# The last two experts of a mixture-of-experts layer, interleaved at half an expert's down projection

**Profile.** The page is one execution under the profiler, slowest core; times in us unless marked ns, Lnnn a source line. Parts: engine busy times, 40 slices in busy tenths (PEclk is TensorE's granted clock), DMA queues, the critical chain, the costliest instruction groups (busy, mean ns, idle before and its releaser), DMA issues.

```text
span 1139.0 us, 15369 instructions
## 1 busy us (share of the span) xinstructions
PE 1094.0 (96%) x6391; PEld 482.5 (42%) x6391; DVE 271.8 (24%) x701; ACT 154.9 (14%) x326; POOL 8.3 (1%) x20
## 2 busy tenths in 40 slices
PE   9999999999999999999999989999899998999996
PEld 7788885533333333333333333333333333333332
DVE  1698842451111111111111111111111111111101
ACT  3453441400000000000000000000000000000000
POOL 1000000000000000000000000000000000000000
PEclk9999999999999999999999989999899999999998
DMA  9933199699999999999999999999999999999993
GB/s 289 332 103 111 74 307 369 247 428 425 430 425 429 427 426 428 427 428 425 428 426 428 426 428 428 426 429 425 427 426 427 429 427 426 426 430 426 429 423 128
DMA packets 54294, 432.73 MB, mean 380 GB/s; under 512 B 5139, under 2 KB 23902, under 8 KB 29262
## 3 DMA queue, kind: packets, MB, share of 16 engines
q1 hardware_dynamic: 53536, 431.04, 91.4%
q0 software_dynamic: 320, 0.43, 0.2%
q10 hardware_dynamic: 366, 0.15, 0.1%
HBM read 430.56 MB, written 1.05 MB: 379 GB/s over the span
## 4 chain that ended last, share of the span: by engine, by line
PE 84%; DMA 11%; issue 2%; DVE 1%; ACT 1%; POOL 0%; DVEq 0%; SPq 0%; ACTq 0%; POOLq 0%
PE psum L835 34%; PE psum L866 18%; DMA arena<-in_w_gate_up 11%; PE psum L631 5%; PE psum L876 4%; PE psum L804 4%; PE psum L541 4%; PE psum L857 3%; PE psum L679 2%; PE psum L706 2%; PE psum L824 2%; PE psum L850 1%; PE psum L813 1%; PE psum L514 1%; PE psum L622 1%
## 5 line engine op out<-in xcount | busy, mean ns | idle before, releaser
L835 PE MATMUL psum<-arena 128*64 128x512 f32 x2048 | 457.9, 604 | 27.5 <-issue 21.4
L835 PEld LDWEIGHTS psum<-arena 128*64 128x64 f32 x2048 | 145.8, 139 | 334.4 <-issue 320.8
L866 PE MATMUL psum<-arena 128*64 128x512 f32 x1024 | 229.0, 600 | 0.0
L1464 DVE TENSOR_SCALAR arena<-psum 128x512 f32<-128x512 f32 x32 | 22.1, 692 | 746.2 <-PE psum L835 740.4
L866 PEld LDWEIGHTS psum<-arena 128*64 128x64 f32 x1024 | 71.2, 138 | 156.3 <-issue 156.3
L1143 ACT COPY arena<-psum 128x256 f32<-128x256 f32 x32 | 11.9, 373 | 545.5 <-PE psum L813 545.5
L876 PE MATMUL psum<-arena 64*128 64x512 f32 x256 | 63.6, 615 | 0.7 <-ACT arena L1156 0.7
L631 PE MATMUL psum<-arena 128*128 128x256 f32 x256 | 59.0, 380 | 0.3 <-ACT arena L1039 0.3
L1156 ACT COPY arena<-psum 128x512 f32<-128x512 f32 x32 | 18.8, 586 | 279.7 <-PE psum L866 279.7
L631 PEld LDWEIGHTS psum<-arena 128*128 128x128 f32 x256 | 47.7, 190 | 7.3 <-ACT arena L1039 0.5
L804 PE MATMUL psum<-arena 128*128 128x64 bf16 x1488 | 48.4, 193 | 2.3
(11 more groups left out here) (222 smaller groups left out, 537.6 us busy)
## 6 DMA issues: line engine op xcount, KB each, us to landing
arena<-in_w_gate_up SPq DMA_DIRECT2D x128, 2048.0 KB, 30.5
arena<-in_w_down SPq DMA_DIRECT2D x63, 2048.0 KB, 30.0
arena<-in_w_in SPq DMA_DIRECT2D x9, 1024.0 KB, 6.2
arena<-in_w_in SPq DMA_DIRECT2D x8, 512.0 KB, 8.7
arena<-in_w_out SPq DMA_DIRECT2D x2, 2048.0 KB, 14.2
arena<-in_x SPq DMA_DIRECT2D x4, 512.0 KB, 17.3
arena<-in_w_o_mla SPq DMA_DIRECT2D x1, 2048.0 KB, 11.4
arena<-in_conv_pw_w SPq DMA_DIRECT2D x1, 2048.0 KB, 15.9
```

Of the source, the lines that this page charges most:

```text
L835: last = mm(b[64 * half:64 * half + 64, :], xe[i][:, k, :], slot_gu[slot][:, j, o + half * 512:o + half * 512 + 512], start=(k == 0 and fi ...
L866: last = mm(Y[64 * c:64 * c + 64, :], aT[:, j, 64 * h:64 * h + 64], slot_dn[slot][:, j, c * 512:(c + 1) * 512], start=False, stop=(h == DC ...
```

**Starting point.**

| what | before |
|---|---|
| median of 3 runs | 1140.44 us |
| the profiled execution's own time | 1140.91 us |
| its span in the trace | 1139.0 us |
| TensorE (PE) busy | 1094.0 us, 96% of the span |
| VectorE (DVE) busy | 271.8 us, 24% |
| ScalarE (ACT) busy | 154.9 us, 14% |
| moved by DMA | 432.73 MB, mean 380 GB/s |
| chain that ended last, by engine | PE 84%, DMA 11% |

**Reference program.**

```python
D_MODEL, N_EXPERTS, TOP_K, D_FF = 1024, 32, 4, 1024
def expert_block(args):
    xb, wb, e = args
    gu = xb @ w_gate_up[e] + b_gate_up[e]
    g, u = gu[:, :D_FF], gu[:, D_FF:]
    g = jnp.minimum(g, SWIGLU_LIMIT)
    u = jnp.clip(u, -SWIGLU_LIMIT, SWIGLU_LIMIT)
    act = (u + 1) * (g * jax.nn.sigmoid(SWIGLU_ALPHA * g))
    return (act @ w_down[e] + b_down[e]) * wb[:, None]
```

**Modification.** The order of the last eight pieces becomes: down half 0 of expert 30, the four gate and up pieces of 31, down half 1 of 30, the two down pieces of 31. TensorE uses them in that order. Expert 31's activation is transposed into bank X and its down projection is summed in bank G, as bank Y holds expert 30's sum longer; the scatter of 30 now stands between 31's down bias and its down matmuls.

```diff
@@ -144,14 +144,16 @@
 def gate_up_piece(n, c):
 
     if n == E - 1:
-        return PER * n + c
+        return PER * n - 1 + c
     return PER * n - 2 + c if n else c
 
 
 def down_piece(n, h):
 
-    if n >= E - 2:
+    if n == E - 1:
         return PER * n + 4 + h
+    if n == E - 2:
+        return PER * n + 4 + 5 * h
     return PER * n + 8 + h
 
 
@@ -843,19 +845,24 @@
                 for c in range(GC):
                     gate_up_part(i, c, pieces[c]).then_inc(S.used, 1)
 
-            def turn_act(n):
+            def turn_act(n, b=Y):
                 pe.wait_ge(S.act_ready, n + 1)
                 cols_of = a_s.rearrange("p (q j) -> p j q", j=DR)
                 for j in range(DR):
-                    last = nc.tensor.transpose(Y[:, j * P:(j + 1) * P], cols_of[:, j, :], ident)
+                    last = nc.tensor.transpose(b[:, j * P:(j + 1) * P], cols_of[:, j, :], ident)
                 last.then_inc(S.aT_done, 1)
 
-            def down(n, p, pieces, in_pieces=False):
-                pe.wait_ge(S.aT_ready, n + 1)
+            def down_bias(p, b=Y):
                 for c in range(2):
                     rows_of = slice(E * (2 + c), E * (3 + c))
-                    mm(Y[64 * c:64 * c + 64, :], pick[p][rows_of, :], biasgu[rows_of, 0:512], start=True, stop=False)
-                for h in range(DC):
+                    mm(b[64 * c:64 * c + 64, :], pick[p][rows_of, :], biasgu[rows_of, 0:512], start=True, stop=False)
+
+            def down(n, p, pieces, halves=range(DC), b=Y, in_pieces=False):
+                if 0 in halves:
+                    pe.wait_ge(S.aT_ready, n + 1)
+                    if not in_pieces:
+                        down_bias(p)
+                for h in halves:
                     slot, loads = pieces[h]
                     if h == 0 or not in_pieces:
                         pe.wait_ge(in_slot[slot], loads)
@@ -863,7 +870,7 @@
                         if h and in_pieces:
                             pe.wait_ge(in_last[j], 16)
                         for c in range(2):
-                            last = mm(Y[64 * c:64 * c + 64, :], aT[:, j, 64 * h:64 * h + 64],
+                            last = mm(b[64 * c:64 * c + 64, :], aT[:, j, 64 * h:64 * h + 64],
                                       slot_dn[slot][:, j, c * 512:(c + 1) * 512], start=False,
                                       stop=(h == DC - 1 and j == DR - 1))
                     last.then_inc(S.used, 1)
@@ -914,16 +921,18 @@
                     biases(n + 1, (u + 1) % ROUND, True)
                     scatter(n - 1, SIDE[u - 1])
             turn_act(E - 2)
-            down(E - 2, ROUND - 1, dn_of(E - 2))
+            down(E - 2, ROUND - 1, dn_of(E - 2), halves=[0])
             pe.wait_ge(S.xe_ready, E)
             for c in range(GC):
                 gate_up_part(SIDE[0], c, gu_of(E - 1)[c]).then_inc(S.used, 1)
-                if c == 0:
-                    scatter(E - 2, SIDE[-1])
                 if c == 1:
                     turn(E - 1, SIDE[0])
-            turn_act(E - 1)
-            down(E - 1, 0, dn_of(E - 1), in_pieces=True)
+            down(E - 2, ROUND - 1, dn_of(E - 2), halves=[1])
+            pe.wait_ge(S.sT_ready, E)
+            turn_act(E - 1, X)
+            down_bias(0, G)
+            scatter(E - 2, SIDE[-1])
+            down(E - 1, 0, dn_of(E - 1), b=G, in_pieces=True)
             scatter(E - 1, SIDE[0])
             pe.wait_ge(S.overflow_ready, 1)
             count = pe.value_load(ovni[0:1, :], min_val=0, max_val=EXTRA)
@@ -1146,14 +1155,14 @@
                 act.wait_ge(S.g_ready, n + 1)
                 f(sg, g_s, ACT.Sigmoid, scale=ALPHA).then_inc(S.sg_ready, 1)
 
-            def act_out(n):
+            def act_out(n, b=Y):
                 act.wait_ge(S.aT_done, n + 1)
-                nc.scalar.copy(aT, Y.rearrange("p (c s) -> p c s", c=4)).then_inc(S.aT_ready, 1)
-
-            def result_out(n, last_act=None):
+                nc.scalar.copy(aT, b.rearrange("p (c s) -> p c s", c=4)).then_inc(S.aT_ready, 1)
+
+            def result_out(n, last_act=None, b=Y):
                 if last_act is not None:
                     act.wait_ge(S.act_ready, last_act + 1)
-                nc.scalar.copy(y_s, Y).then_inc(S.y_ready, 1)
+                nc.scalar.copy(y_s, b).then_inc(S.y_ready, 1)
 
             turned_out(0, SIDE[-1])
             sigmoid(0)
@@ -1166,13 +1175,13 @@
                     act.wait_ge(S.used, PER * n + 4)
                     result_out(n - 1, n)
             act_out(E - 2)
-            act.wait_ge(S.used, PER * (E - 1))
-            result_out(E - 2, E - 2)
             turned_out(E - 1, SIDE[0])
             sigmoid(E - 1)
-            act_out(E - 1)
+            act.wait_ge(S.used, PER * E - 2)
+            result_out(E - 2, E - 1)
+            act_out(E - 1, X)
             act.wait_ge(S.used, PER * E)
-            result_out(E - 1)
+            result_out(E - 1, b=psum[:, 4, :])
             act.wait_ge(S.overflow_ready, 1)
             count = act.value_load(ovni[0:1, :], min_val=0, max_val=EXTRA)
             with act.If(count > 0):
@@ -1557,7 +1566,7 @@
                     build(ROUND * it + (2 + u), after, (u + 1) % ROUND, 0)
                     n = ROUND * it + (1 + u)
                     activations(n, PER * n + 2, after)
-            activations(E - 1, PER * (E - 1) + 4)
+            activations(E - 1, PER * (E - 1) + 3)
             dve.wait_ge(S.overflow_ready, 1)
             count = dve.value_load(ovni[0:1, :], min_val=0, max_val=EXTRA)
             with dve.If(count > 0):
```

**Effect.** Run time stayed within half a per cent, down by 0.47%.

| | kernel before | changed kernel |
|---|---|---|
| median, 6 runs each | 1140.82 us | 1136.24 us (1135.86 to 1136.70) |
| ratio | | 0.9953, 95% interval 0.9936 to 0.9969 |
| span of the profiled execution | 1139.0 us | 1134.6 us |
| TensorE busy | 1094.0 us | 1090.8 us |
| end of expert 31's down matmuls | 1131.40 us | 1126.77 us |

The kernel is 4.6 us faster (1140.82 - 1136.24), 0.4%. From the end of the last down to the end of the span it takes 7.6 us before (1139.0 - 1131.40) and 7.8 us after (1134.6 - 1126.77), so all of the gain lies ahead of that end. The ratio is not the quotient of the medians, which is 0.9960: a ratio and its interval are worked out from all the times, not from the middle ones alone.

The account below looks back on a forecast made before the run. Weights bound the kernel until 1112.14, then TensorE's chain: half ends 1115.7, plus transposition 0.76, bias 1.0, scatter 1.92, down 7.02 gives 1126.4 instead of 1131.40. So 1140.44 - 5.0 = 1135.4 us, 8 in 10 between 1134.1 and 1138.0.

Parts of the forecast that it names:

- The step that the weights' arrival sets the pace up to the third piece from the end, and TensorE's own chain behind it: Last experts: weights set the pace until that piece lands at 1112.14, TensorE waiting about 1.5 us; then TensorE sets the end.
- The step that the activation hides under the wait and the half of expert 30's down: Expert 31's activation runs from near 1110.6 under TensorE's wait and expert 30's second down half, which ends at 1115.7.
- The step that nothing then idles and the clock stays up: After that half, no idle time, full clock: transposition 0.76, bias about 1.0, scatter 1.92, down 7.02 us, ending at 1126.4.
- The step that the last weights do not stop it: Expert 31's down: DMA share 0.41 until 1122 and 0.05 behind it, last half first used near 1122.9, so no wait.
- The step that the clock is a large part of the gain: Expert 31's bias and down: at full clock about 1.0 and 7.02 us instead of 1.97 and 9.25 at 1.2 GHz.
- The step that the scatter moved into this place costs its 1.92 us: Expert 30's scatter, moved in from earlier, costs 1.92 us ahead of expert 31's down; even so 5.0 us go.
- The strongest way to the other side: TensorE's clock falls after the wait near 1111, stays low for 10.7 us: about +9, 1144.5 us; no separate chance given.

**Why the prediction was right.**

The main cause of the measured gain of 4.6 us is that TensorE no longer idles while the last expert's activation is computed. Before, it idled 2.89 us there, and again 0.66 us for a copy, with its granted clock then at 0.50, the 1.2 GHz level: the bias took 1.97 us and the down matmuls 9.25 us. After, it goes from half a down projection of the expert before straight into the transposition, and bias and down take 1.00 and 7.04 us at a clock of 1.00. That takes away 3.55 us of idle time and 3.18 us of low clock, and the scatter that moved into this place gives 1.92 us back.

- The step that the weights' arrival sets the pace up to the third piece from the end, and TensorE's own chain behind it: right. TensorE's use of that piece started at 1112.14 us before and at 1112.47 after, each time as soon as it had landed, first as the last gate and up piece and then as half a down projection. TensorE waited 1.27 us for it, and 0.33 us for the piece ahead of it, where about 1.5 us for the one had been expected.
- The step that the activation hides under the wait and the half of expert 30's down: right. It ran from 1111.25 to 1114.06 us, and the half ended at 1116.12. It began 0.65 us later than the 1110.6 of the forecast (whose own terms, five stretches of 3.51 us from 1092.51 and a short transposition of 0.37, give 1110.4); there were 2 us to spare, so that cost nothing.
- The step that nothing then idles and the clock stays up: right. Transposition, bias, scatter and down took 0.68, 1.00, 1.92 and 7.04 us, 10.65 in all with the gaps, where 10.7 had been forecast; down ended at 1126.77 us where 1126.4 had been, and 0.33 of that difference is the later landing.
- The step that the last weights do not stop it: right. The 32 records of down ran 7.04 us from 1119.72 without a wait, though the margin was small: the DMA share was 0.22 until 1123.0 us and 0 behind it, and the last half was first used near 1123.2.
- The step that the clock is a large part of the gain: shown by a kernel that leaves the order as it was and only adds five matmuls that nobody reads to the idle time. It took 1138.09 us against 1141.32, ratio 0.9970 (0.9959 to 0.9980), with down at 7.04 instead of 9.25 us and bias at 1.07 instead of 1.97. In the trace the two make 3.11 us, the medians differ by 3.23. That also rules out that the order of loads and uses is what counts by itself. The Trainium skill, TensorE: Matmul & The Clock Gate, in Part 1 on the clock gate, says that the array gets half or all of its clock pulses by how busy TensorE has lately been; by that rule the five useless matmuls should help, and the trace agrees (0.50 without them, 1.00 with them).
- The step that the scatter moved into this place costs its 1.92 us: right in the trace, and it is why the change brings 4.9 us on the chain and not the 6.8 us that it takes away.
- The strongest way to the other side was that the clock falls after the wait near 1111 us: it didn't. TensorE idled 1.27 us there and the clock read 1.00 in every stretch behind it. Only one execution of each kernel was traced; that the six times of the changed kernel lie within 0.84 us of each other makes a fall in one of the others unlikely, as the fall before cost 3.18 us.
- Predicted was 1135.4 us, measured 1136.24. The forecast took 5.0 us off a median of 1140.44; the measured difference is 4.6 us off 1140.82, so 0.38 us of the miss is the median of the kernel before, which moved with three more executions. By the medians the change is 0.4%, within the 0.5% to which the forecast gave 0.70, but the ratio's interval, 0.9936 to 0.9969, reaches over the bound of 0.995, so the runs don't settle on which side of it the gain lies.

What the prediction didn't say is how little of the gain needs the interleaving. With the five added matmuls and the other banks, and the old order of loads and uses, the kernel took 1137.27 us against 1141.32 (ratio 0.9967): 4.05 of the 4.58 us. The banks alone gave 1.2 us (1139.91 against 1141.13, ratio 0.9984, interval 0.9971 to 0.9996), with the low clock still there; added to the five matmuls they shortened the chain by 0.67 us (12.42 to 11.75). The new order with the old bank took 1136.94 us against 1141.13 (ratio 0.9961): the banks save a wait of 0.66 us for the readout of expert 30's sum. Between the changed kernel and the old order with five added matmuls and the other banks there is a difference on the chain, 10.65 against 11.75 us, which the times are too coarse to confirm.

One run stays unexplained. Ten added matmuls and the other banks in the old order made the chain 2.5 us shorter (13.02 against 15.53 us), but the median only 0.7 us (1140.39 against 1141.13). The traced execution had lost most of 3.5 us far ahead of the last expert, between 200 and 400 us, where its granted clock was 0.97 against 0.99; whether the others did is not shown.

**What to carry to other kernels.**

Where a matrix engine idles a few microseconds for a small serial step, read the granted clock of the stretch behind it before pricing the gap: here 3.6 us of idle time cost another 3.2 us in matmuls at half clock. Price the gap with its aftermath, and what is moved in to fill it at its full length on the chain; a bank of its own for the next sum lets that filling start without waiting for the readout. Before a large reordering, try a few matmuls that nobody reads in the gap: that shows how much of the gain is clock. They must fit in it: five (ratio 0.9970) did, ten (ratio 0.9993) held up the work behind them and hid the gain.

**What the runs showed of the hardware.**

- In the kernel before the clock fell behind 2.89 us of idle time, 0.76 us of work and 0.66 us of idle time. It read 0.96 in the stretch 1117 to 1120 and 0.50 from 1120 on; the fall lies in the second gap, with 1.00 until 1119.6 and 0.50 from 1119.9. With the gap between gate and up and the transposition cut to 0.35 us by the five added matmuls it stayed at 1.00, though the 0.66 us behind the transposition were still there. A single gap of 1.27 us, in the changed kernel, left it at 1.00 too.
- One gap of 3 us is enough: with the other banks alone, where nothing idles behind the transposition, the clock fell as well, and in the traced execution sooner. TensorE idled from 1115.83 to 1118.82; the clock read 1.00 until 1118.0 and 0.50 from 1118.8, still within that gap, and the transposition already took 1.10 us instead of 0.76. Filling the second gap alone doesn't save the clock.
- A float32 matmul with 512 moving columns has two records in the trace, 0.21 us each at full clock (4.29 us for 20 records). Counting records as matmuls made an experiment twice too long.
- TensorE's work did not slow the last weights: they moved at a DMA share of 0.51 and 207 GB/s in 1115.87 to 1118.76 before, with TensorE idle, and at 0.50 and 205 GB/s in 1116.05 to 1119.65 after, with TensorE fully busy.
